# Output and down projections: one 512-column matmul for the upper weight part, and units of one chunk

**Profiler page.** The page is one execution under the profiler, slowest core; times in us unless marked ns, Lnnn a source line. Parts: engine busy times, 40 slices in busy tenths (PEclk is TensorE's granted clock), DMA queues, the critical chain, the costliest instruction groups (busy, mean ns, idle before and its releaser), DMA issues.

```text
span 1308.0 us, 25841 instructions
## 1 busy us (share of the span) xinstructions
PE 1231.3 (94%) x9988; PEld 1162.9 (89%) x9988; DVE 873.5 (67%) x1280; ACT 664.2 (51%) x967; POOL 342.9 (26%) x326
## 2 busy tenths in 40 slices
PE   6888889999999999999999799999999979999998
PEld 6887768988999999999968799999998669999998
DVE  4757545434666798965727578888557575888953
ACT  3567663224444565643427655554344664565631
POOL 3124102000000355520200315554017111355510
PEclk9989989999999999999999899999999999999999
DMA  7533220023655555555432355554544314455552
GB/s 274 183 105 129 95 65 2 4 81 99 210 185 169 194 177 176 177 177 180 159 113 84 104 166 174 178 171 171 183 165 139 111 65 149 174 176 178 181 172 81
DMA packets 53703, 188.84 MB, mean 144 GB/s; under 512 B 6000, under 2 KB 6128, under 8 KB 53232
## 3 DMA queue, kind: packets, MB, share of 16 engines
q1 hardware_dynamic: 52016, 182.47, 41.3%
q10 hardware_dynamic: 1600, 5.12, 1.2%
HBM read 186.52 MB, written 1.05 MB: 143 GB/s over the span
## 4 chain that ended last, share of the span: by engine, by line
PE 78%; DVE 10%; ACT 7%; issue 3%; POOL 1%; DMA 0%; ACTq 0%; POOLq 0%; DVEq 0%
PE psA L453 65%; PE psB L453 12%; ACT arena L1065 4%; DVE arena L1623 3%; DVE rounded L1620 2%; DVE arena L1620 2%; ACT L1065 2%; ACT rounded L1065 1%; DMA arena<-in_par 0%; DVE arena L1926 0%; DVE rounded L1623 0%; POOL rounded L1533 0%; POOL arena L1453 0%; PE psB L695 0%; PE psB L666 0%
## 5 line engine op out<-in xcount | busy, mean ns | idle before, releaser
L453 PE MATMUL psA<-rounded,rounded 128*128 128x256 f32 (+1 forms) x7968 | 1023.5, 291 | 48.6 <-DVE rounded L1620 24.0
L453 PEld LDWEIGHTS psA<-rounded,rounded 128*128 128x128 f32 x7968 | 993.8, 194 | 74.5 <-DVE rounded L1620 27.7
L1620 DVE TENSOR_TENSOR rounded<-arena,rounded 128x1024 fp32r<-128x1024 f32 (+1 forms) x354 | 443.6, 1272 | 119.8 <-ACT rounded L1065 114.5
L1065 ACT ACTIVATE rounded<-arena 128x1024 fp32r<-128x1024 f32 (+1 forms) x438 | 387.2, 928 | 223.0 <-PE psA L453 111.2
L1453 POOL TENSOR_TENSOR arena<-arena 128x256 f32<-128x256 f32 (+1 forms) x134 | 166.0, 1247 | 693.5 <-ACT arena L1065 272.0
L1065 ACT ACTIVATE arena<-arena 128x256 f32<-128x256 f32 (+5 forms) x280 | 148.9, 563 | 198.8 <-DVE arena L1620 140.6
L1623 DVE SCALAR_TENSOR_TENSOR arena<-arena 128x255 f32<-128x255 f32 (+4 forms) x334 | 174.8, 567 | 50.5 <-ACT arena L1065 40.1
L453 PE MATMUL psB<-arena 64*64 64x64 f32 (+8 forms) x1884 | 198.5, 282 | 8.7 <-DVE arena L1620 4.6
L453 PEld LDWEIGHTS psB<-arena 64*64 64x64 f32 (+3 forms) x1884 | 157.0, 162 | 37.9 <-issue 22.8
L1535 POOL TENSOR_TENSOR rounded<-arena,rounded 128x256 f32 (+1 forms) x66 | 87.5, 1326 | 9.5 <-POOL rounded L1533 8.0
L1065 ACT ACTIVATE arena<-psA 128x512 f32<-128x512 f32 (+1 forms) x52 | 25.5, 497 | 104.8 <-PE psA L453 104.4
(11 more groups left out here) (68 smaller groups left out, 156.5 us busy)
## 6 DMA issues: line engine op xcount, KB each, us to landing
arena<-in_w SPq DMA_DIRECT2D x344, 512.0 KB, 3.2
arena<-in_x SPq DMA_DIRECT2D x2, 512.0 KB, 6.3
arena<-in_mem ACTq DMA_DIRECT2D x2, 512.0 KB, 6.0
arena<-in_x ACTq DMA_DIRECT2D x1, 1024.0 KB, 5.7
arena<-in_con ACTq DMA_DIRECT2D x1, 1024.0 KB, 5.4
out<-arena SPq DMA_DIRECT2D x1, 1024.0 KB, 3.8
arena<-in_con ACTq DMA_DIRECT2D x1, 992.0 KB, 8.7
arena<-in_par ACTq DMA_DIRECT2D x1, 264.0 KB, 2.8
```

Source lines behind the costliest of these rows:

```text
L453: ins_ = nc.tensor.matmul(o, l, r, start=start, stop=stop, skip_group_check=shared)
L1065: return nc.scalar.activation(o, i, f, **kw)
L1620: return V.tensor_tensor(o, a, b, op)
```

**Starting point.**

| what | before |
|---|---|
| median of 3 runs | 1308.1 us |
| profiled execution, its span | 1309.84 us, 1308.0 us |
| TensorE busy (share of the span) | 1231.3 us (94%) |
| TensorE weight load busy | 1162.9 us (89%) |
| VectorE busy | 873.5 us (67%) |
| ScalarE busy | 664.2 us (51%) |
| GpSimd busy | 342.9 us (26%) |
| share of TensorE in the chain that ended last | 78% |
| mean granted clock of TensorE | 0.98 |

**Task.**

```python
x = x + merged @ w_out[l]                                        # wo
x = x + conv_ffn(x, norm2_g[l], w_up[l], conv_w[l], conv_b[l], w_down[l])   # down0
h = h + mlstm_mixer(...)      # ends in  h.astype(x.dtype) @ w_out   (aw)
h = h + conv_ffn_2(...)       # ends in  (jax.nn.silu(gate) * val) @ w_down   (down1)
h = h + moba_mixer(...)       # ends in  o @ w_o   (bo)
h = h + conv_ffn_2(...)       # down2
```

**Change tried.** Each of the six projections now opens one bank per chunk. The upper part of a weight block is multiplied with the upper and the rest of the input in one matmul of 512 columns, whose results lie side by side in the bank; the rest of the weight is multiplied with the upper part of the input in a second matmul of 256 columns, into the first half. VectorE adds both halves to the residual one after the other. The units are 8 per projection: 1 slot each in the output projections, 2.75 slots in the down projections. The tiles of float32r views are merged, so that one view can span both input parts. The first two units of the mLSTM output projection (aw) take their first six chunks before their last two. The lists for aw and bo, the other calls and the semaphore counts follow in the same way and are left out here.

```diff
-    return [f"up{f}.{u}" for u in range(KF)] + [f"down{f}.{u}" for u in range(KD // 2)]
+    return [f"up{f}.{u}" for u in range(KF)] + [f"down{f}.{m}" for m in range(KD)]
...
-       + [f"wo{u}" for u in range(4)] + ffn_units(0)
+       + [f"wo{m}" for m in range(KD)] + ffn_units(0)
...
-        blocks += 12 if n.startswith("br") else 2 * KF if n.startswith("down") else 2 * KD
+        blocks += (12 if n.startswith("br") else KF if n.startswith("down")
+                   else KD if n[:2] in ("wo", "aw", "bo") else 2 * KD)
...
+        def both(x, k):
+
+            a, b = fr(x[0][:, k, :]), fr(x[1][:, k, :])
+            assert a.tensor.name == b.tensor.name
+            return bass.AP(tensor=a.tensor, offset=min(a.offset, b.offset),
+                           ap=[list(a.ap[0]), [abs(a.offset - b.offset), 2]] + [list(y) for y in a.ap[1:]])
...
+            def mm_sum(o, w, x, k, start, stop):
+
+                mm(o[:, :], w[0], both(x, k), start, False)
+                return mm(o[:, 0:T], w[1], fr(x[0][:, k, :]), False, stop)
+
+            def project_sum(names, src, nk=KD, ready_k=None):
+
+                for n, name in enumerate(names):
+                    o = open_(name)
+                    for k in range(nk):
+                        w = weights(1)
+                        if ready_k and n == 0:
+                            ready_k(k)
+                        last = mm_sum(o, w, src, k, k == 0, k == nk - 1)
+                    close(last, name)
+
+            def project_sum_first(names, src, wait, per):
+
+                o = [open_(n) for n in names]
+                assert state["blk"] == 0
+                w = [[], []]
+                for m in range(2):
+                    w[m] = [weights(1) for k in range(KD)]
+                    if m:
+                        state["inc"] = False
+                    for k in range(6):
+                        if m == 0:
+                            ready(pe, wait, k // per + 1)
+                        mm_sum(o[m], w[m][k], src, k, k == 0, False)
+                for m in range(2):
+                    for k in range(6, KD):
+                        if m == 0:
+                            ready(pe, wait, k // per + 1)
+                        elif k == 6:
+                            state["inc"] = True
+                        last = mm_sum(o[m], w[m][k], src, k, False, k == KD - 1)
+                    close(last, names[m])
...
-            project([f"wo{u}" for u in range(4)], (mgH, mg))
+            project_sum([f"wo{m}" for m in range(KD)], (mgH, mg))
...
-                for u in range(KD // 2):
-                    name = f"down{f}.{u}"
-                    o = open_(name)
-                    for m in range(2):
-                        for k in range(KF):
-                            w = weights(1)
-                            if u == 0 and m == 0:
-                                ready(pe, "act_ready", f * UPS + k + 1)
-                            last = mm3(o[:, m * T:(m + 1) * T], w, part((AH, AL), slice(0, P), k),
-                                       k == 0, k == KF - 1)
-                    close(last, name)
+                project_sum([f"down{f}.{m}" for m in range(KD)], (AH, AL), KF,
+                            lambda k: ready(pe, "act_ready", f * UPS + k + 1))
...
-            project_first("aw0", (hrH, hr), "hr_rest", 2)
-            project([f"aw{u}" for u in range(1, 4)], (hrH, hr))
+            project_sum_first(["aw0", "aw1"], (hrH, hr), "hr_rest", 2)
+            project_sum([f"aw{m}" for m in range(2, KD)], (hrH, hr))
...
-                for u, name in enumerate(units):
+                for k, name in enumerate(units):
                     split_to(SLOT_END[name] + 2)
-                    ready(act, x, u + 1)
-                    for k in (2 * u, 2 * u + 1):
-                        A(fr(GX[tag][0][:, k, :]), xT[:, k, :], ACT.Copy, scale=pcol(g, k))\
-                            .then_inc(sem(f"xg_{tag}_upper"), 1)
+                    ready(act, x, k + 1)
+                    A(fr(GX[tag][0][:, k, :]), xT[:, k, :], ACT.Copy, scale=pcol(g, k))\
+                        .then_inc(sem(f"xg_{tag}_upper"), 1)
...
-                    ready(pool, x, u + 1)
+                    ready(pool, x, 2 * u + 2)
...
             def residual(names, s, tag=None, g=None):
-                for u, name in enumerate(names):
-                    c = slice(2 * u, 2 * u + 2)
-                    step(tt(xT[:, c, :], xT[:, c, :], take(name).rearrange("p (c n) -> p c n", c=2), ALU.add))
-                    V.memset(small[:, 124:125], 0.0).then_inc(free(name), 1)
+                for k, name in enumerate(names):
+                    o = take(name)
+                    step(tt(xT[:, k, :], xT[:, k, :], o[:, 0:T], ALU.add))
+                    release(tt(xT[:, k, :], xT[:, k, :], o[:, T:2 * T], ALU.add), name)
+                    dve.wait_ge(*freed(name))
                     V.memset(small[:, 125:126], 0.0).then_inc(sem(s), 1)
                     if tag:
-                        for k in (2 * u, 2 * u + 1):
-                            ready(dve, f"xg_{tag}_upper", k + 1)
-                            stt(fr(GX[tag][1][:, k, :]), xT[:, k, :], pcol(g, k), rd(GX[tag][0][:, k, :]),
-                                ALU.mult, ALU.subtract).then_inc(sem(f"xg_{tag}"), 1)
+                        ready(dve, f"xg_{tag}_upper", k + 1)
+                        stt(fr(GX[tag][1][:, k, :]), xT[:, k, :], pcol(g, k), rd(GX[tag][0][:, k, :]),
+                            ALU.mult, ALU.subtract).then_inc(sem(f"xg_{tag}"), 1)
...
```

More of the change, by code:

```diff
@@ L129 @@
        "mk0", "mk1", "mv0", "mv1"] + [f"br{m}.{n}" for m, n in BR]
-       + [f"wo{u}" for u in range(4)] + ffn_units(0)
+       + [f"wo{m}" for m in range(KD)] + ffn_units(0)
        + ["lq0", "lq1", "lk0", "lk1", "lv00", "lv01", "lv10", "lv11", "lo0", "lo1", "lo2", "lo3"]
-       + [f"aw{u}" for u in range(4)] + ffn_units(1)
+       + [f"aw{m}" for m in range(KD)] + ffn_units(1)
        + [f"bq{u}" for u in range(4)] + [f"bk{u}" for u in range(4)] + ["bv00", "bv01", "bv10", "bv11"]
-       + [f"bo{u}" for u in range(4)] + ffn_units(2))
+       + [f"bo{m}" for m in range(KD)] + ffn_units(2))
 def slot_ends():
@@ L223, in program @@
         places = [(4 * i, 4 * i + 4) for i in range(RING + HRING)] + [
-            (62.5, 70.5), (70.5, 78.5), (78.5, 90.5), (90.5, 102.5), (104.5, 126.5), (126.5, 148.5),
-            (152.5, 160.5), (160.5, 168.5), (168.5, 176.5), (176.5, 184.5), (184.5, 192.5), (201, 205)]
+            (62.5, 78.5), (78.5, 104.5), (104.5, 160.5), (160.5, 206)]
         rounded = [nc.alloc_sbuf_tensor_at(f"rounded{i}", [P, int((b - a) * KB)], F32R,
@@ L442, in _ @@
                     slot(i, j)
-            ready(sp, "x_final", 4)
+            ready(sp, "x_final", KD)
             sp.dma_start(out, xT).then_inc(sem("stored"), 16)
@@ L1016, in _ @@
             ready(pe, "ao_rest", 8)
-            project([f"bo{u}" for u in range(4)], (aoH, ao))
+            project_sum([f"bo{m}" for m in range(KD)], (aoH, ao))
             ffn(2, "r6")
@@ L1282, in ffn @@
             def ffn(f, rms_, g, xready):
-                gained(f"f{f}", g, [xready[0] + str(u) for u in range(4)], xready[1])
+                gained(f"f{f}", g, [xready[0] + str(m) for m in range(KD)], xready[1])
                 if f == 0:
@@ L1327, in _ @@
             ffn(0, "r2", "n2", ("wo", "x1"))
-            gained("l", "an", [f"down0.{u}" for u in range(4)], "x2")
+            gained("l", "an", [f"down0.{m}" for m in range(KD)], "x2")
             split_to(SLOT_END["lq0"] + 3)
@@ L1399, in _ @@
             ffn(1, "r4", "f0", ("aw", "x3"))
-            gained("b", "bn", [f"down1.{u}" for u in range(4)], "x4")
+            gained("b", "bn", [f"down1.{m}" for m in range(KD)], "x4")
             split_to(SLOT_END["bq0"] + 3)
@@ L1445, in _ @@
             ffn(2, "r6", "f1", ("bo", "x5"))
-            for u in range(4):
-                split_to(SLOT_END[f"down2.{u}"] + 2)
+            for m in range(KD):
+                split_to(SLOT_END[f"down2.{m}"] + 2)
         @block.gpsimd
@@ L1955, in ffn @@
                 split_to(s0 + 2 * UPS + 4)
-                residual([f"down{f}.{u}" for u in range(4)], s, tag, g2)
+                residual([f"down{f}.{m}" for m in range(KD)], s, tag, g2)
             dve.wait_ge(sem("ld_x2"), 16)
             dve.wait_ge(sem("ld_par2"), 16)
-            residual([f"wo{u}" for u in range(4)], "x1", "f0", "n2")
+            residual([f"wo{m}" for m in range(KD)], "x1", "f0", "n2")
             ffn(0, "r2", "n2", "x2", "l", "an")
@@ L2053, in _ @@
             gated(3)
-            residual([f"aw{u}" for u in range(4)], "x3", "f1", "f0")
+            residual([f"aw{m}" for m in range(KD)], "x3", "f1", "f0")
             ffn(1, "r4", "f0", "x4", "b", "bn")
@@ L2118, in _ @@
                     a_max(h + 2)
-            residual([f"bo{u}" for u in range(4)], "x5", "f2", "f1")
```

(1 more changed line is left out.)

**Forecast.** TensorE was taken to bound all six stages, with VectorE falling behind in the output projections after the change. 1308 - 6 (down projections) + 15 (output projections) = 1317, shaded to 1316 us, range 1305 to 1324.

**After the run.** Slower: a run takes 0.57% more time than it did.

The kernel after the change takes 1316.26 us (median of 6 runs, 1314.85 to 1317.64) where the kernel before takes 1308.28 us beside it: ratio 1.0057, 95% interval 1.0044 to 1.007. It is slower by about 8 us. The profiled execution took 1315.16 us, with a span of 1313.4 us (before: 1309.84 and 1308.0).

A forecast was written before the change was run, and what follows sets the result against it.

The forecast's parts named there:

- The chain per unit: Output projections: VectorE's serial work per one-slot unit takes 3.85 us, against 2.77 us on TensorE for the slot.
- The pieces that the forecast lists: Output projections, per unit: adds and memset 1.05 us, ScalarE's copy and weight split 1.55, VectorE's own split 1.2.
- The lag and the stall: Output projections: VectorE falls behind 1.1 us per unit; loss 4.5 us each, about 6 in the mLSTM one, 15 in all.
- The place of the wait: Next projection's seventh block, taken at 27.5 us before the change, must wait for the last remainder, ready at 32.
- The down projections: 528 blocks at 347 ns, 13 ns saved each: 7 us, less some 0.3 us per projection, about 6 us gained.
- the price of the 512-column matmul: New weight block: between 213 ns at 2.4 GHz and 236 ns measured with waits; block 333 to 356 ns, taken as 347.
- The sum: Whole kernel: 1308 minus 6 plus 15 makes 1317 us, shaded to 1316; slower by over 0.3% given chance 0.68.
- nothing later gives the loss back: After the output projections: nothing later has slack on TensorE to return their 15 us loss.

**Why the prediction came out right in its sum, and what two of its terms missed.**

**The main cause.** The kernel is slower because the three output projections were cut into units of one weight slot, whose serial work on VectorE and ScalarE takes 3.67 us while TensorE needs about 2.8 us for the slot. The stages (wo, aw and bo) grew from 28.9, 31.0 and 28.9 us to 32.6, 35.9 and 32.6, 12.35 us in all. With these stages put back as before, and the down projections left changed, the kernel took 1305.81 us (0.9976 of before). With the change kept and only the weight split moved ahead of the waits it took 1306.07 us (0.9977). With three 256-column matmuls put back in those stages but the units kept it took 1316.56 us, no less than the change's 1316.26. So the units and their chain cost, the wide matmul does not.

**The chain per unit, forecast at 3.85 us: right, 5% too long.** It measured 3.66 to 3.68 us. The pieces that the forecast lists, 1.05, 1.55 and 1.2, add up to 3.80 and not to 3.85, which alters little. The forecast took its pieces from single operations (two adds, a copy, two weight splits) and their hand-overs; the traced chain has just these, in this order, with VectorE's difference hidden behind ScalarE's split. A split that stood behind the copy in ScalarE's stream ended 1.5 us after the residual's hand-over, and once it was moved ahead in the stream VectorE's 0.46 us wait for it was gone. In the Trainium skill, "TensorE: Matmul & The Clock Gate", section "Architectural detail: the array is 16× 32×32, not 1× 128×128", ScalarE and VectorE are strictly first in, first out; the trace agrees.

**The lag and the stall, forecast at 4.5 us per output projection and 6 us in the mLSTM one: right in kind, too large.** Measured are 3.7, 4.9 and 3.7 us, 12.35 against the forecast 15. TensorE kept its pace at first, as two slots lie split ahead, and then started every unit on VectorE's delivery, 3.66 us apart. The place of the wait was another than forecast: the stall was put at the next projection's wait for the last chunk's rest, ready 32 us after the start of the stage. In bo that rest was ready 31.2 us after the start, and the waits of TensorE that the profile shows are for weight slots, 0.65 us before each of the last two units and 1.23 us before the next projection's second slot. Seven turns of a chain that is 0.18 us shorter account for 1.3 us per stage, somewhat more than the 0.8 to 1.1 us by which the estimate was high. Leaving out one of the two adds shortened the chain to 3.21 us and gave 8.3 us back.

**The down projections, forecast at 6 us gained: too large; this is the step that missed.** The forecast put a block at 347 ns, 13 ns less than before. Two of the three down stages of the profiled execution ran at 347 ns and gained 2.1 us each; the third ran at 353 ns and gained 0.8 us, its second add at the end included. The sum was 4.9 us. In the four other kernels the first two down stages took 60.6 us, as at 353 ns, 1.0 us less than before, and the kernel with only the down projections changed was some 2 to 3 us faster (1305.81 us against 1307.85, ratio 0.9976, interval 0.996 to 0.9993). The step that failed is the price of the 512-column matmul, taken as 227 ns: with 120 ns for the 256-column one, 353 leaves 233. Why a block ran now at 347, now at 353 ns stays open.

**The sum, forecast at 1316 us: met, 1316.26 us, because a loss and a gain were both sized too large.** 15 minus 6 is 9, shaded to 8; 12.35 minus 4.9 is 7.5, and the medians differ by 8.0. That the total came so close is in part luck, as errors of 2.7 and 1.1 us stood against each other. The profiled executions differ by only 5.4 us, as 2.05 us went the other way outside the six projections, among it a stretch with the granted clock at 0.94 before and 1.00 after. The claim that nothing later gives the loss back held: the up projections behind wo and bo (from the sum of squares to the end of the wait in the down projection) took 136.4 us in both profiles. Those behind aw took 137.9 us before and 136.4 after, but 136.4 as well with the output projections put back, so these 1.5 us are not the loss coming back.

**What to carry to other kernels.**

When a unit of the pacing engine is cut in half, the work that comes once per unit on the engines that feed it (adds, hand-overs, waits for a neighbour) is not cut with it: add up that serial chain for one new unit, and compare it with the new unit's time on the pacing engine. If it is longer, look first at the order: here moving a weight split ahead of a wait brought back 10 us with no work taken away. A right total is no proof of its terms; check each against its own stretch.

**What was not expected of the hardware.**

The same pair of matmuls, 512 and 256 columns on one weight block, ran at two paces with the granted clock at 1.00 in both: 347 ns in down0 and down1 of the changed kernel's profile, 353 ns in its down2, and the 60.6 us of down0 and down1 in the four other kernels fit 353 ns too. Nothing in the traces tells why; it stays open.

VectorE's difference of 256 columns took 0.48 us alone and 0.82 us in the units where GpSimd squared a pair of chunks (1.04 us) at the same time. Here in bo of the changed kernel:

```profile
1091.89 1.04 POOL L1488 TENSOR_TENSOR arena<-arena 128x512 f32<-128x512 f32 x1 [7.92 <-DVE arena L1935]
1092.39 0.82 DVE L1658 SCALAR_TENSOR_TENSOR rounded<-arena,rounded 128x256 fp32r<-128x256 f32 x1 [0.58 <-ACT rounded L1101]
```

The Trainium skill, "SBUF — State Buffer", section "SBUF: two separate sides", says that a VectorE operation with two inputs in SBUF and a GpSimd operation that reads SBUF exclude each other for a whole instruction. The 0.82 us agrees in kind: the difference starts in the middle of GpSimd's square and ends 0.3 us after it, though alone it takes 0.48. It cost nothing in the change, as ScalarE's split ended no sooner. With the weight split moved ahead of the waits it lengthened VectorE's units: the square took 1.96 us, the difference 1.26, and such a unit 3.24 us where one without a square took 2.43, though TensorE still did not wait.
